# Routing an encoder layer on the unnormalized sums, with more top-k rounds ahead of the expert stage

### What does this kernel compute?

```python
def expert_choice_moe(x, w_router, w_gate, w_up, w_down):    # once for prompt, once for sample
    cap = CAPACITY_FACTOR * n_tok // N_EXPERTS               # 128 or 64
    aff = jax.nn.softmax(jnp.matmul(xt, w_router).astype(jnp.float32), axis=-1)
    gate, idx = lax.top_k(aff.T, cap)
    xg = xt[idx]
    h = jax.nn.silu(jnp.einsum('ecd,edf->ecf', xg, w_gate)) * jnp.einsum('ecd,edf->ecf', xg, w_up)
    y = jnp.einsum('ecf,efd->ecd', h, w_down) * gate[..., None].astype(x.dtype)
    return jnp.zeros_like(xt).at[idx.reshape(-1)].add(y.reshape(-1, D))
...
    x = x + jnp.matmul(mixed, w_o)                           # "x2" in the kernel
    x = x + expert_choice_moe(rmsnorm(x, norm2), ...)
```

### What was edited?

The router takes the transposed sums `x2` in place of the normalized rows; `norm2` (times 32) is multiplied into the router's weights once, and the row's reciprocal root enters as the scale of the exponential. The copies of the transposes and the normalization move from VectorE to ScalarE. Twelve top-k rounds of the prompt lists, not eight, are placed into tiles 9 to 11. A sample list is kept as two halves of 256: four late rounds work on the sample lists alone (256 columns), four on all lists (512 columns), and the first of the eight runs at the end of `output_and_router`. Sample halves are merged as prompt halves are. Expert 0's third and fourth weight loads wait until its two gathers have landed.

```diff
-HALF_ROW, SAMPLE_ROW = 32, 64
+HALF_ROW, SAMPLE_ROW, SAMPLE_HALF_ROW = 32, 64, 96
-EARLY_TOP_ROUNDS = 8
+EARLY_TOP_ROUNDS = 12
+TOP_ROUNDS = EARLY_TOP_ROUNDS + CAP_S // 8
 # TensorE, output_and_router
                     if there(t):
                         product(t, i, 0)
...
+                        if there(u):
+                            transpose_rows(u, 1 - i)        # of x_res, waits for summed
+                        if there(v):
+                            transpose_affinities(v, i)
                         product(t, i, 1)
...
+                        if is_last:
+                            transpose_rows(t, i)
+                        if there(u):
+                            route(u, 1 - i)
+                    elif there(u):
+                        route(u, 1 - i)
+                        keep_busy(pe, p, 1, 3)
+                        transpose_affinities(v, i)
+                    else:
+                        keep_busy(pe, p, 1, 5)
+                        transpose_affinities(v, i)
 # ScalarE
+                    if there(t) and there(u):
+                        keep_hT(u, 1 - i)                   # ACT.Copy of the transposes, two halves
+                    if there(v):
+                        keep_affinities(v)
+                    if there(t):
+                        square(t, i)
+                    if is_last:
+                        keep_hT(t, i)
+                    if there(u):
+                        exponentiate(u, 1 - i)              # scale=col(iu, 1)
+                    if there(t):
+                        normalize(t, r, i)                  # xn = x_res * rstd
 # VectorE
+                dve.tensor_scalar(p.norm2[:, :], p.norm2[:, :], math.sqrt(D), None, ALU.mult)
+                dve.tensor_tensor(w_r[:, :, :], w_r[:, :, :], p.norm2[:, :]..., ALU.mult)
-                early = {9: (1, 2), 10: (1, 2), 11: (1, 1)}
+                early = {9: (3, 0, 2), 10: (2, 0, 2), 11: (2, 1, 0)}
                 def step(t, r, i):
                     if there(t):
                         dve.wait_ge(x_loaded[i], 16 * (r + 1))
+                        add_rows(t, i, 0)
+                        early_rounds(t, 0)
+                        add_rows(t, i, 1)
+                        early_rounds(t, 1)
                     if there(t - 1):
                         softmax(t - 1, 1 - i)
-                    if there(t):
...
-                        dve.tensor_scalar(xn[:, i, :], x_res[:, i, :], col(i, 1), math.sqrt(D), ALU.mult, ALU.mult)
-                        early_rounds(t, 0)
...
-                            dve.tensor_tensor(hT[:, ks, :], bank(p, 4 + c)..., p.norm2[:, ks]..., ALU.mult)
-                        early_rounds(t, 1)
+                    early_rounds(t, 2)
                 pairs(dve, step, 1)
+                dve.wait_ge(aff_kept, TILES)
+                for k in range(EARLY_TOP_ROUNDS, LATE_TOP_ROUNDS):      # one round
+                    find_top(dve, p, *late_round(k))
+def late_round(k):
+    n = k - EARLY_TOP_ROUNDS
+    lists, width = (SAMPLE_LISTS, SAMPLE_HALF) if n < SAMPLE_ROUNDS else (ALL_LISTS, HALF)
+    return lists, width, k, SAMPLE_LIST // 8 + n
 # SyncE, experts
+                        if x.is_first and n == 2:
+                            for g in range(2):
+                                sp.wait_ge(gathered[g], 16)
                         slot = (len(LOADS) * x.i + n) % RAW
 # TensorE, experts
-                for rows, k in TOP_ROUNDS_LEFT:
+                for _, width, k, _ in TOP_ROUNDS_LEFT:
                     pe.wait_ge(p.top_removed, k)
-                    keep_busy(pe, p, 5, 8)
+                    keep_busy(pe, p, 5, 8 if width == HALF else 4)
```

More of the change, by code:

```diff
@@ L52 @@
 SLOTS = CAP_P + CAP_S
-HALF_ROW, SAMPLE_ROW = 32, 64
-LIST_ROWS = SAMPLE_ROW + EXPERTS
-HALF = N_PROMPT // 2
-EARLY_TOP_ROUNDS = 8
-SAMPLE_LIST = 8 * EARLY_TOP_ROUNDS
+HALF_ROW, SAMPLE_ROW, SAMPLE_HALF_ROW = 32, 64, 96
+LIST_ROWS = SAMPLE_HALF_ROW + EXPERTS
+LIST_COLS = 2 * SAMPLE_ROW
+HALF, SAMPLE_HALF = N_PROMPT // 2, N_SAMPLE // 2
+EARLY_TOP_ROUNDS = 12
+SAMPLE_LIST = CAP_P - CAP_S
+TOP_ROUNDS = EARLY_TOP_ROUNDS + CAP_S // 8
 ROUND = 16
@@ L1078, in output_and_router @@
         squares = p.sb("squares_o", [P, D], stack=st)
-        hT = p.sb("hT", [P, KT, P], stack=st)
+        hT = p.sb("hT", [P, 2, KT, P], stack=st)
         stats = p.sb("stats_o", [P, 2, 8], stack=st)
@@ L1098, in output_and_router @@
         xn_stored = [sem(f"xn_stored{i}") for i in range(2)]
-        xn_transposed = sem("xn_transposed")
+        x_transposed = sem("x2_transposed")
+        router_scaled = sem("router_scaled")
         hT_ready = sem("hT_ready")
@@ L1117, in col, with routed_bank @@
             return stats[:, i, c:c + width]
+        def routed_bank(t):
+            return bank(p, 0 if isinstance(t, int) and t == TILES - 1 else 6, EXPERTS)
         def pairs(eng, step, lags=0):
@@ L1202, in product, with transpose_rows @@
                     mm.then_inc(products, 1)
+                def transpose_rows(u, iu):
+                    for c in range(2):
+                        pe.wait_ge(summed, 2 * u + c + 1)
+                        ge(pe, hT_ready, 2 * u - 1 + c)
+                        for b in range(4):
+                            kt = 4 * c + b
+                            mm = pe.transpose(bank(p, 4 + c, P, b * P), x_res[:, iu, kt * P:(kt + 1) * P], p.ident[:, :])
+                        mm.then_inc(x_transposed, 1)
@@ new lines, in route @@
+                def route(u, iu):
+                    pe.wait_ge(hT_ready, 2 * u + 2)
+                    if isinstance(u, int) and u == 0:
+                        pe.wait_ge(router_scaled, 2)
+                    if not (isinstance(u, int) and u == TILES - 1):
+                        ge(pe, aff_ready, u)
+                    for kt in range(KT):
+                        mm = pe.matmul(routed_bank(u), hT[:, iu, kt, :], w_r[:, kt, :],
+                                       start=(kt == 0), stop=(kt == KT - 1))
+                    mm.then_inc(routed, 1)
@@ L1204, in step, with transpose_affinities @@
+                def transpose_affinities(v, iv):
+                    pe.wait_ge(aff_ready, v + 1)
+                    ge(pe, aff_kept, v)
+                    pe.transpose(bank(p, 7, P)[0:EXPERTS, :], e_logits[:, iv, :], p.ident[:, :]
+                                 ).then_inc(aff_transposed, 1)
                 def step(t, r, i):
+                    u, v = t - 1, t - 2
+                    is_last = isinstance(t, int) and t == TILES - 1
                     if there(t):
                         product(t, i, 0)
-                    u, iu = t - 1, 1 - i
@@ L1210, in step @@
[L1210 to L1219, removed]
@@ L1220, in step @@
-                    if there(t):
-                        product(t, i, 1)
[L1222 to L1240, removed]
+                        if there(u):
+                            transpose_rows(u, 1 - i)
@@ L1260, in _, with square, keep_hT @@
                         round_mixed(1, 1)
+                def square(t, i):
+                    act.wait_ge(summed, 2 * t + 2)
+                    ge(act, squared, t)
+                    ge(act, aff_ready, t - 1)
+                    act.activation(squares[:, :], x_res[:, i, :], ACT.Square, accum_out=col(i, 0)).then_inc(squared, 1)
+                def keep_hT(u, iu):
+                    for c in range(2):
+                        act.wait_ge(x_transposed, 2 * u + c + 1)
+                        ge(act, routed, u - 1)
+                        act.activation(hT[:, iu, 4 * c:4 * c + 4, :], bank(p, 4 + c).rearrange("p (k n) -> p k n", n=P),
+                                       ACT.Copy).then_inc(hT_ready, 1)
@@ new lines, in exponentiate, with normalize @@
+                def exponentiate(u, iu):
+                    act.wait_ge(negmax_ready, u + 1)
+                    ge(act, aff_transposed, u - 1)
+                    act.activation(e_logits[:, iu, :], routed_bank(u), ACT.Exp, bias=col(iu, 3),
+                                   scale=col(iu, 1), accum_out=col(iu, 4)).then_inc(exp_done, 1)
+                def normalize(t, r, i):
+                    act.wait_ge(rstd_ready, t + 1)
+                    if not isinstance(t, int) or t >= 2:
+                        act.wait_ge(xn_stored[i], 16 * r)
+                    act.activation(xn[:, i, :], x_res[:, i, :], ACT.Copy, scale=col(i, 1)).then_inc(normed, 1)
@@ new lines, in keep_affinities @@
+                def keep_affinities(v):
+                    act.wait_ge(aff_transposed, v + 1)
+                    if isinstance(v, int) and v == 0:
+                        act.wait_ge(lists_cleared, 3)
+                    row, tile = 0, v
+                    if isinstance(v, int) and v >= N_PROMPT // P:
+                        half, tile = divmod(v - N_PROMPT // P, SAMPLE_HALF // P)
+                        row = (SAMPLE_ROW, SAMPLE_HALF_ROW)[half]
```

(155 more changed lines are left out.)

11 lines of the change are left out of this document (1 added, 10 removed).

### What does the profiler show before the change?

One profiled execution on the slowest core, in us unless ns is written; L12 is line 12 of the kernel. 1 busy time (PEld: TensorE's weight loads), 2 busy tenths in 40 slices (PEclk: granted clock), 3 DMA queues, 4 the chain that ended last, 5 costly groups with the idle time before them and its releaser, 6 DMA issues.

```text
span 1803.6 us, 31613 instructions
## 1 busy us (share of the span) xinstructions
PE 1750.9 (97%) x11030; PEld 1604.5 (89%) x11030; DVE 1188.4 (66%) x2314; ACT 1031.5 (57%) x2032; POOL 408.5 (23%) x563
## 2 busy tenths in 40 slices
PE   9999999899999999999999999999999999999994
PEld 9789798799999988888899999999999999999993
DVE  4442434377777864237778777787777877778776
ACT  4333333288888982121466666666666666666665
POOL 1222302254445542220100111001111011110113
PEclk9999999999999999999999999999999999999997
DMA  7555635654544743333677787777777678786784
GB/s 233 128 166 188 180 112 154 165 162 144 142 142 139 206 116 132 105 127 138 237 254 248 268 263 228 262 241 265 264 225 267 241 258 267 227 269 240 255 296 187
DMA packets 203612, 367.13 MB, mean 204 GB/s; under 512 B 39183, under 2 KB 64783, under 8 KB 202959
## 3 DMA queue, kind: packets, MB, share of 16 engines
q1 hardware_dynamic: 190268, 320.92, 53.4%
q0 software_dynamic: 13248, 44.96, 9.6%
HBM read 321.67 MB, written 50.45 MB: 206 GB/s over the span
## 4 chain that ended last, share of the span: by engine, by line
PE 48%; DVE 3%; ACT 1%; POOL 1%; issue 0%; DMA 0%; DVEq 0%; ACTq 0%; POOLq 0%
PE psum L2038 21%; PE psum L2040 10%; PE psum L2057 3%; PE psum L2059 3%; PE psum L2061 3%; PE psum L2058 3%; PE psum L2060 3%; DVE weight_parts L1715 1%; PE psum L2022 1%; PE psum L2019 1%; DVE raw_weights L1777 1%; ACT weight_parts L1901 0%; DVE top_at L1371 0%; DVE affT L1373 0%; ACT xT_e L1933 0%
## 5 line engine op out<-in xcount | busy, mean ns | idle before, releaser
L2038 PE MATMUL psum<-x_parts,weight_parts 128*128 128x384 f32 x2048 | 583.6, 359 | 0.0
L2040 PE MATMUL psum<-x_parts,weight_parts 128*128 128x192 f32 x2048 | 513.2, 251 | 0.0
L1715 DVE TENSOR_TENSOR weight_parts<-raw_weights,weight_parts 128x1024 fp32r<-128x1024 f32 x384 | 451.6, 1222 | 69.5 <-ACT weight_parts L1901 69.5
L1901 ACT ACTIVATE weight_parts<-raw_weights 128x1024 fp32r<-128x1024 f32 x384 | 382.3, 1055 | 28.1 <-PE psum L2061 16.4
L2040 PEld LDWEIGHTS psum<-x_parts,weight_parts 128*128 128x128 f32 x2048 | 392.1, 191 | 0.6
L2038 PEld LDWEIGHTS psum<-x_parts,weight_parts 128*128 128x128 f32 x2048 | 384.6, 188 | 0.6
L584 PE MATMUL psum<-x_hi,w_parts 128*128 128x512 f32 x624 | 193.9, 390 | 1.6 <-DVE kS L451 1.6
L1652 POOL DMA_INDIRECT x<-y_p,index x15 | 24.1, 1609 | 635.7 <-DVE y_s L1772 635.7
L1928 ACT ACTIVATE h_parts<-up_sum 128x192 fp32r<-128x192 f32 x128 | 46.7, 365 | 173.7 <-DVE up_sum L1730 173.7
L584 PEld LDWEIGHTS psum<-x_hi,w_parts 128*128 128x128 f32 x624 | 117.2, 188 | 28.7 <-issue 4.6
L828 POOL TENSOR_TENSOR logits_da<-logits_da 128x512 f32<-128x512 f32 (+1 forms) x96 | 103.8, 1103 | 165.5 <-DVE logits_da L916 165.5
(11 more groups left out here) (212 smaller groups left out, 3184.1 us busy)
## 6 DMA issues: line engine op xcount, KB each, us to landing
raw_weights<-in_w_gate SPq DMA_DIRECT2D x32, 2048.0 KB, 8.0
raw_weights<-in_w_up SPq DMA_DIRECT2D x32, 2048.0 KB, 9.0
raw_weights<-in_w_down SPq DMA_DIRECT2D x32, 2048.0 KB, 8.5
mixed<-in_w_in SPq DMA_DIRECT2D x96, 256.0 KB, 4.2
q_parts<-q SPq DMA_DIRECT2D x188, 128.0 KB, 3.0
bias_da<-da_rows SPq DMA_DIRECT2D x31, 512.0 KB, 4.3
q<-mixed POOLq DMA_DIRECT2D x96, 128.0 KB, 3.0
mixed<-in_x SPq DMA_DIRECT2D x12, 512.0 KB, 6.1
```

Source lines behind the costliest of these rows:

```text
L1715: dve.tensor_tensor(part_half(u, 1, half), src, part_half(u, 0, half).bitcast(F32), ALU.subtract).then_inc(split, 1)
L1901: act.activation(part_half(u, 0, half), src, ACT.Copy).then_inc(rounded, 1)
L2038: pe.matmul(out.rearrange("p (h n) -> p h n", h=2), w[:, 0, k, cols], x_parts[:, k, :, :], start=(k == 0), stop=False)
L2040: mm = pe.matmul(out[:, 0:SLOTS], w[:, 1, k, cols], x_parts[:, k, 0, :], start=False, stop=(k == KT - 1))
```

### How fast was the old version?

| | |
|---|---|
| time, median of 3 runs | 1806.59 us (1806.35 to 1806.81) |
| the profiled execution: time, span | 1805.39 us, 1803.6 us |
| TensorE busy (products, weight loads) | 1750.9 us (97%), 1604.5 us (89%) |
| VectorE, ScalarE, GpSimd busy | 1188.4, 1031.5, 408.5 us |
| DMA | 367.13 MB, mean 204 GB/s |

### Did it help?

About level: a run takes 0.21% less time than it did.

The changed kernel took 1803.38 us (1800.77 to 1806.78, ten runs) against 1806.96 us (1805.22 to 1809.93, ten runs) of the kernel before: a ratio of 0.9979, 95% interval 0.9971 to 0.9988. The forecast was 1797.5 us. The profiled execution took 1803.89 us, with a span of 1802.1 us.

What follows compares the result with a forecast made beforehand. TensorE, busy 97% of the span, was taken to wait only on a VectorE chain ahead of the first expert product; 5.4 + 3.2 - 0.3 + 0.8 = 9.1 us gained, predicting 1797.5 us, range 1794.0 to 1801.5.

Steps and rivals of the forecast that it cites:

- the last sum and the first top-k round on the sample lists: Stretch after the output projection: 11.8 us falls to 6.4, one round, two softmaxes, transpose and copy of affinities; 5.4 less.
- The eight late top-k rounds: VectorE before the token lists: four rounds scan 256 columns, 1.5 us each, not 2.3; 3.2 less, 0.3 back at block's end.
- The two weight loads that are held back: Expert 0's held loads should be hidden: the load has 14 us, against a median landing of 11.7 us.
- the rival that the four extra early rounds would all delay the last sum: Last three tiles: 9.2 us delays the last sum, late load stalls TensorE 2 us more; 1809 us; slower 0.05.
- The path up to the last sum: From the first product of the output projection to the last sum: forecast difference 0.
- The token lists: Between the late rounds and the gathers: lists gain 0.1 us.
- The gathers of expert 0's rows: Between token lists and first expert product: with no weight load beside them they gain about 0.7 us.

### Why was the prediction wrong?

**The main cause.** In the profiles, the part that the change works on, from the first product of the output projection to the first expert product, became 3.7 us shorter, not 9.1. Of the 5.4 us that are missing, 3.4 lie between the last sum and the first top-k round on the sample lists: that path shrank by 2.0 us, where 5.4 were forecast (11.8 to 9.7, not to 6.4). The forecast followed it along VectorE, with one top-k round and two softmaxes, and put TensorE's queue at nothing. But the path runs through that queue: both remaining router products (4.81 us, of which the second cannot start before ScalarE has copied the last transposes), then 16 dummy matmuls (3.97 us) that stand ahead of the affinity transposes.

With the dummies left out, and nothing else changed, the time from the last softmax maximum to that top-k round was 2.20 us, against 3.32 to 4.32 us in the three profiles that have the tail as changed: the dummies cost 1.1 to 2.1 us, and 2.1 in the profile compared here. The other 1.2 us over the forecast's 6.4 are router products that ran largely at half clock (4.81 us; 3.64 at full clock in another profile of the same kernel). As an estimate from these rows, the path without dummies and with the router at full clock takes 7.22 - (4.43 - 3.64) = 6.4 us. That is the forecast's number, but no run shows it. The kernel without dummies took 1802.0 us where the changed kernel, timed beside it, took 1804.6; the intervals of their two ratios to the kernel before overlap (0.9972 to 0.9991, and 0.9981 to 1.0000), so it is the trace that shows this, not the totals alone.

**The clock's share.** In one execution the granted clock was 0.5 (the lower level, 1.2 GHz) over most of this path, in another of the same kernel only at its end, and the path took 9.7 and 7.9 us. The 11.8 us that the forecast started from have a drop of the clock in them too: in two more profiles of the kernel before, the path took 10.5 us. Where the drop spared more of the path both before and after, the stretch from the output projection to the first expert product took 204.7 to 205.0 us before the change and 200.5 us after it: a gain of 4.2 to 4.5 us, still half of what was forecast. With 16 wide dummies placed ahead of the router products the path took 9.8 us, 1.9 more than where the router products ran at full clock without them. So added work delayed the path by about its own 1.95 us, and that it held the clock is not shown. The Trainium skill, "TensorE: Matmul & The Clock Gate", Part 1, names two levels of this clock, 1.2 and 2.4 GHz; the windows here agree, with 0.50 and 1.00.

**What was right.** The eight late top-k rounds went from 18.45 to 15.60 us, 2.85 less against 2.9 forecast: a scan of 256 columns took 0.42 us, where 0.43 was worked out. The two weight loads that are held back until the gathers have landed never stall TensorE in expert 0: its only wait there is 0.6 us, for the last operand of the first product. And the rival that the four extra early rounds would all delay the last sum of the output projection did not come true: that sum waited 0.74 us for TensorE, with VectorE idle.

**Smaller terms, mis-sized.** The path up to the last sum was taken as unchanged and grew by 0.87 us: one tile's products now repeat every 13.73 us, not 13.64, some 1.1 us over the twelve tiles; part of it came back, as the last sum starts right at the end of its product, where before it started 0.4 us later. The affinity transpose now stands between the row transposes and the second half of the products; that this is the reason was not tested. Timeline of before, then after:

```profile
712.06 5.72 PE L1199 MATMUL psum<-w_o_parts,mixed_parts 128*128 128x512 f32 x24
...
725.70 5.72 PE L1199 MATMUL psum<-w_o_parts,mixed_parts 128*128 128x512 f32 x24
```

```profile
714.40 5.75 PE L1206 MATMUL psum<-w_o_parts,mixed_parts 128*128 128x512 f32 x24
...
728.13 5.75 PE L1206 MATMUL psum<-w_o_parts,mixed_parts 128*128 128x512 f32 x24
```

The token lists were to gain 0.1 us and lost 0.52: four products that flip the second halves of the lists in place of two, for which VectorE now waits 1.23 us (0.78 before). The gathers of expert 0's rows were to gain 0.7 us from having no weight traffic beside them and gained 0.17, landing after 5.5 and 4.8 us (5.2 and 4.7 before): in the kernel before, the loads had all but ended when the gathers began. The hold's worth is another. Without it, in the changed kernel, where the loads start later and the lists are ready sooner, the first expert product comes 4.1 us later after its lists. That kernel took 1807.0 us, 2.4 more than with the hold, and the whole gain is gone (a ratio of 1.0005 to before).

**What stays open.** By the spans of the two profiles the whole kernel gained only 1.5 us, since the part ahead of the output projection, for which the forecast had no change, lost 2.2 us. All five profiles with the change show 3.4 us at half clock near 126 us, in code that the change does not touch, and in the first of them 1.6 us are lost there; none of the three profiles without it does. The waits ahead of it are alike. Why it comes with the change was not found, and no experiment here takes it away. The two later profiles of the kernel before come from another chip than four of the five with the change. But on one and the same chip the granted clock, as the mean of a whole run, had a median of 0.989 in 31 runs of the kernel before and of 0.986 in ten of the changed one; where in those runs the clock dropped is not recorded. The medians of two sets of runs differed by 3.6 and 1.2 us.

### What carries over to other kernels?

When a chain is shortened at its end, walk every engine's queue in program order over that stretch, and charge what stands ahead there, dummy matmuls too. A transfer that was harmless at its old place can land on the path once the work around it moves: here holding two loads back was worth 4.1 us in the profiles and 2.4 us in the medians, and without it nothing of the change's gain was left. And where the gain hangs on a few microseconds, take more than one profile: one stretch differed by 1.8 us between two executions of one kernel, with the clock's drop.

### What did the runs show of the hardware?

The granted clock fell to 0.5 while TensorE was busy without a gap: in one execution from 840 us on, during the router products (2.00 us busy in the 2.00 us ahead of that, at a clock of 1.00), in another of the same kernel only at 844 us, during the dummies behind them. The gather of 128 rows of 4 KB landed after 5.5 us with no weight load beside it, and after 9.3 us with two weight loads of 2 MB under way.
